# Differential attention in one fp32r kernel: V as the stationary operand, two query blocks moving, square sums by one-column products

## The diff under test

- `av` works on a pair of blocks: the stationary operand is a high or low part of V (128 keys by 128 features), the moving one the transposed maps of two blocks (256 columns). It has 24 matmuls of 256 columns per pair; before, a block had 8 of 256 and 8 of 128. The output has the features on partitions.
- Since queries are now columns, the division by the first map's sum is made on the map: ScalarE scales `probs_a` by `1/sum` (`scale`), and `combine` waits for it. `o_part`, `o_sum` and `o_square` go; `o_evac` copies and squares the 256 columns of a pair, and `square_sums` sums over features by two products with a column of ones.
- The reciprocal norms are spread by eight transposes of a broadcast column (`o_rows`), and VectorE multiplies (`o_norm`); GpSimd's multiplication and ScalarE's `o_copy` go.
- VectorE's order becomes factors(g+1), bias(g+2), combine(g+1), low part(g). The projections come 24 and 12 matmuls in turn, 24 where `av` follows, and 6 of them are put before the transposes of a head's first block.
- VectorE's low parts for the output projection (`o_lo`) move from the last head's blocks behind them.

```diff
-        o_t = at("o_head", AR + 31, [P, 2, CH, P])
+        o_f = at("o_head_T", AR + 31, [P, 2, SEQ])
...
-        aT = at("att_T", AR + 63, [P, 2, 2, CH, P], F32R)
-        o_p = at("o_part", AR + 79, [P, 2, P])
-        junk = at("square_out", AR + 80, [P, P])
+        aT = at("att_T", AR + 63, [P, 2, CH, 2, P], F32R)
+        o_sq = at("o_squares", AR + 79, [P, 2 * P])
...
-        QM = 18
-        O_STD, O_STEP = 2, 4
+        NQPAIR = NB // 2
+        QPAIRS = CH // 2
+        O_STD, O_RSTD, O_ROWS = 1, 2, 3
 
         def qkv_range(g):
 
-            lo, hi = min(max(QM * (g + 1), 0), 144 * (ATT_HEADS - 1)), min(max(QM * (g + 2), 0), 144 * (ATT_HEADS - 1))
+            lo, hi = (min(36 * (i // 2) + 24 * (i % 2), 144 * (ATT_HEADS - 1)) for i in (g + 1, g + 2))
             cut = hi // 24 * 24
...
+        def square_sums(pe, p):
+            h, i = p // QPAIRS, p % QPAIRS
+            pe.wait_ge(s_on, p + 1)
+            for x in range(2):
+                o = 256 + 8 * (h % 2) + 2 * i + x
+                mm = pe.matmul(pG[:, 0, o:o + 1], o_sq[:, x * P:(x + 1) * P], ones[:, 0:1], start=True, stop=True,
+                               skip_group_check=True)
+            mm.then_inc(s_oms, 1)
...
-            def av(g):
-                h, i = g // CH, g % 2
-                pe.wait_ge(s_aTl, g + 1)
+            def av(p):
+                h = p // QPAIRS
+                pe.wait_ge(s_aTl, 2 * p + 2)
                 pe.wait_ge(s_vl, h + 1)
-                if g >= 1:
-                    pe.wait_ge(s_on, g)
-                o = pG[:, 0, 256 * i:256 * i + 256]
+                if p >= 1:
+                    pe.wait_ge(s_on, p)
+                if h:
+                    pe.wait_ge(s_osd, h)
                 for c in range(CH):
-                    pe.matmul(o, aT[:, i, 0, c], v_hl[:, h % 2, c], start=(c == 0), stop=False, skip_group_check=True)
-                    mm = pe.matmul(o[:, 0:P], aT[:, i, 1, c], v_hl[:, h % 2, c, 0], start=False, stop=(c == CH - 1),
-                                   skip_group_check=True)
+                    for x, (v, a) in enumerate(((0, 0), (0, 1), (1, 0))):
+                        mm = pe.matmul(pG[:, 0, 0:256], v_hl[:, h % 2, c, v], aT[:, a, c].rearrange("p s q -> p (s q)"),
+                                       start=(c == 0 and x == 0), stop=(c == CH - 1 and x == 2), skip_group_check=True)
                 mm.then_inc(s_av, 1)
...
-            def o_step(h):
-                pe.wait_ge(s_of, h + 1)
-                step(lambda c: o_t[:, h % 2, c], s_oT, s_oe, h + 1)
+            def o_rows(h):
+                pe.wait_ge(s_ors, h + 1)
+                step(lambda c: o_rs[:, h % 2, c:c + 1].to_broadcast([P, P]), s_oR, s_of, h + 1)
...
                 if g >= 0:
+                    if g % CH == 0 and g:
+                        first = min(lo + 6, hi)
+                        piece(lo, first)
+                        lo = first
                     pe.wait_ge(s_a, g + 1)
                     step(lambda c: E0[:, g % 3, c * P:(c + 1) * P], s_aT, s_aTl, g + 1)
-                if at_end:
-                    piece(lo, cut)
-                    lo = cut
-                if g >= 1:
-                    av(g - 1)
                 piece(lo, hi)
+                if g >= 2 and g % 2 == 0:
+                    square_sums(pe, g // 2 - 1)
+                if g >= 1 and g % 2:
+                    av(g // 2)
                 if g >= 0 and g % CH == CH - 1 and g + 1 < NB:
                     v_step((g + 1) // CH)
-                if g >= CH and g % CH == O_STEP:
-                    o_step(g // CH - 1)
-            av(NB - 1)
+                if g >= CH and g % CH == O_ROWS:
+                    o_rows(g // CH - 1)
...
+            def scale(g):
+                act.wait_ge(s_r, 2 * g + 2)
+                act.activation(E0[:, g % 3], E0[:, g % 3], ACT.Copy, scale=inv[:, g % 8, 0:1]).then_inc(s_asc, 1)
+
             def a_hi(g):
                 act.wait_ge(s_aT, g + 1)
                 if g >= 2:
-                    act.wait_ge(s_av, g - 1)
-                act.activation(aT[:, g % 2, 0], pG[:, 1].rearrange("p (c q) -> p c q", c=CH), ACT.Copy).then_inc(s_aTh, 1)
...
-            def o_part(g):
-                act.wait_ge(s_av, g + 1)
...
-                act.activation(o_p[:, i], pG[:, 0, 256 * i + P:256 * i + 2 * P], ACT.Copy, scale=inv[:, g % 8, 0:1]
-                               ).then_inc(s_op, 1)
-
-            def o_square(g):
-                h, b = g // CH, g % CH
...
-                act.activation(junk[:], o_t[:, h % 2, b], ACT.Square, accum_out=o_ss[:, h % 2, b:b + 1]).then_inc(s_osq, 1)
+                    act.wait_ge(s_av, g // 2)
+                act.activation(aT[:, 0, :, g % 2], pG[:, 1].rearrange("p (c q) -> p c q", c=CH), ACT.Copy).then_inc(s_aTh, 1)
+
+            def o_evac(p):
+                h, i = p // QPAIRS, p % QPAIRS
+                act.wait_ge(s_av, p + 1)
+                if h >= 2 and i == 0:
+                    act.wait_ge(s_os, 16 * (h - 1))
+                act.activation(o_f[:, h % 2, 256 * i:256 * i + 256], pG[:, 0, 0:256], ACT.Copy)
+                if p >= 1:
+                    act.wait_ge(s_oms, p)
+                act.activation(o_sq[:], pG[:, 0, 0:256], ACT.Square).then_inc(s_on, 1)
...
             def o_std(h):
-                act.wait_ge(s_osq, CH * (h + 1))
-                act.activation(o_sd[:, h % 2], o_ss[:, h % 2], ACT.Sqrt, bias=eps[:, 0:1], scale=1.0 / P).then_inc(s_osd, 1)
+                act.wait_ge(s_oms, QPAIRS * (h + 1))
+                o = 256 + 8 * (h % 2)
+                act.activation(o_sd[:, h % 2], pG[:, 0, o:o + 8], ACT.Sqrt, bias=eps[:, 0:1], scale=1.0 / P
...
+            scale(0)
             for g in range(-1, NB):
                 e = ended(g)
+                if 0 <= g < NB - 1:
+                    scale(g + 1)
+                if g >= 2 and g % 2 == 0:
+                    o_evac(g // 2 - 1)
                 if g >= 0:
                     a_hi(g)
...
-                if g >= 2:
-                    o_square(g - 2)
-                if g >= 1:
-                    o_part(g - 1)
+                if g > CH and g % CH == O_STD:
+                    o_std(g // CH - 1)
...
-            def combine(g):
+            def factors(g):
                 s8 = g % 8
                 dve.wait_ge(s_pe, 2 * g + 2)
                 dve.reciprocal(inv[:, s8], sums[:, s8]).then_inc(s_r, 1)
                 dve.wait_ge(s_r, 2 * g + 1)
-                dve.scalar_tensor_tensor(ratio[:, s8, 0:1], sums[:, s8, 0:1], nlam[:, 0:1], inv[:, s8, 1:2], ALU.mult,
-                                         ALU.mult).then_inc(s_r, 1)
-                dve.wait_ge(s_r, 2 * g + 2)
-                dve.scalar_tensor_tensor(E0[:, g % 3], E1[:, g % 2], ratio[:, s8, 0:1], E0[:, g % 3], ALU.mult, ALU.add
+                dve.tensor_tensor(ratio[:, s8, 0:1], nlam[:, 0:1], inv[:, s8, 1:2], ALU.mult).then_inc(s_r, 1)
+
+            def combine(g):
+                dve.wait_ge(s_asc, g + 1)
+                dve.scalar_tensor_tensor(E0[:, g % 3], E1[:, g % 2], ratio[:, g % 8, 0:1], E0[:, g % 3], ALU.mult, ALU.add
                                          ).then_inc(s_a, 1)
...
-            def o_sum(g):
-                h, b, i = g // CH, g % CH, g % 2
-                dve.wait_ge(s_op, g + 1)
-                if h >= 2 and b == 0:
-                    dve.wait_ge(s_oT, h - 1)
-                dve.scalar_tensor_tensor(o_t[:, h % 2, b], pG[:, 0, 256 * i:256 * i + P], inv[:, g % 8, 0:1], o_p[:, i],
-                                         ALU.mult, ALU.add).then_inc(s_on, 1)
+                dve.tensor_tensor(aT[:, 1, :, g % 2], pG[:, 1].rearrange("p (c q) -> p c q", c=CH),
+                                  aT[:, 0, :, g % 2].bitcast(F32), ALU.subtract).then_inc(s_aTl, 1)
 
...
+            def o_norm(h):
+                dve.wait_ge(s_oR, h + 1)
+                dve.scalar_tensor_tensor(o_f[:, h % 2], o_f[:, h % 2], nlam[:, 4:5], pG[:, 1], ALU.mult, ALU.mult
+                                         ).then_inc(s_of, 1)
...
             for g in range(-1, NB):
                 e = ended(g)
+                if 0 <= g < NB - 1:
+                    factors(g + 1)
                 if 0 <= g < NB - 2:
                     add_bias(g + 2)
+                if 0 <= g < NB - 1:
+                    combine(g + 1)
                 if g >= 0:
                     a_lo(g)
                 if e and e[1] < 2:
                     kq_lo(*e)
-                if 0 <= g < NB - 1:
-                    combine(g + 1)
-                if g >= 1:
-                    o_sum(g - 1)
                 if e and e[2]:
                     split_lo(dve, U_ATT + 3 * e[0] + e[1] + 2)
                 if g >= 0 and g % CH == CH - 1 and g + 1 < NB:
                     v_lo((g + 1) // CH)
-                if g >= CH and g % CH == O_STD:
+                if g >= CH and g % CH == O_RSTD:
                     o_rstd(g // CH - 1)
-                if g > NB - CH:
```

(99 more changed lines are left out.)

## The computation

```python
def block(args):                       # one block of 128 queries, all heads
    qi, i = args
    ...
    sc = jnp.einsum('bqhmd,bkhmd->bhmqk', qi, k).astype(f32) * scale + bias[None, :, None]
    p = jax.nn.softmax(sc, axis=-1)
    a = p[:, :, 0] - lam * p[:, :, 1]
    return jnp.einsum('bhqk,bkhe->bqhe', a.astype(v.dtype), v)

o = lax.map(block, (qb, jnp.arange(nblk)))
o = jnp.moveaxis(o, 0, 1).reshape(bsz, s, H, 2 * dh)
o = rmsnorm(o, subln) * (1.0 - lam_init)          # over the 128 features of a head
return o.reshape(bsz, s, H * 2 * dh) @ w_o
```

## Where the time went without the edit

| | before |
|---|---|
| time, median of 3 (lowest to highest) | 2942.62 us (2939.34 to 2947.57) |
| profiled execution: time / span | 2938.1 / 2936.4 us |
| TensorE busy | 2843.2 us, 97% |
| VectorE busy | 1923.5 us, 66% |
| ScalarE busy | 1162.8 us, 40% |
| mean granted TensorE clock | 0.984 |
| attention blocks in the trace | about 1563 to 2125 us of the span |

### Its profile

One profiled execution on the slowest core, in us unless ns is written; L12 is line 12 of the kernel. 1 busy time (PEld: TensorE's weight loads), 2 busy tenths in 40 slices (PEclk: granted clock), 3 DMA queues, 4 the chain that ended last, 5 costly groups with the idle time before them and its releaser, 6 DMA issues.

```text
span 2936.4 us, 34427 instructions
## 1 busy us (share of the span) xinstructions
PE 2843.2 (97%) x13489; PEld 2265.8 (77%) x13489; DVE 1923.5 (66%) x2492; ACT 1162.8 (40%) x1708; POOL 442.9 (15%) x323
## 2 busy tenths in 40 slices
PE   8999999999999999999999999999799999999999
PEld 6767778767678888877757888888676888887887
DVE  6548866646687666755577677766727866666254
ACT  2223325214343333424245655555614433334342
POOL 0420011460003323202000000000000232222010
PEclk7999999999999999999999999999899999999999
DMA  6344465025232222476540111111133222226453
GB/s 216 110 136 150 157 212 194 29 96 190 84 97 86 79 86 79 147 228 194 170 142 22 43 43 43 43 43 44 64 101 100 87 87 86 81 70 200 137 157 116
DMA packets 361686, 326.60 MB, mean 111 GB/s; under 512 B 11501, under 2 KB 319182, under 8 KB 361486
## 3 DMA queue, kind: packets, MB, share of 16 engines
q1 hardware_dynamic: 348486, 271.61, 29.6%
q0 software_dynamic: 12000, 48.61, 4.5%
q10 hardware_dynamic: 1040, 4.19, 0.4%
HBM read 263.88 MB, written 68.35 MB: 113 GB/s over the span
## 4 chain that ended last, share of the span: by engine, by line
PE 89%; DVE 6%; ACT 2%; DMA 1%; issue 1%; POOL 1%; SPq 0%; ACTq 0%; DVEq 0%; POOLq 0%
PE psum_gemm L1952 20%; PE psum_misc L1952 18%; PE psum_gemm L2398 8%; PE psum_gemm L216 6%; PE psum_gemm L217 6%; PE psum_gemm L220 6%; PE psum_misc L2462 3%; PE psum_gemm L2483 3%; PE psum_gemm L2471 3%; PE psum_gemm L318 2%; PE psum_misc L216 2%; PE psum_misc L217 2%; PE psum_misc L220 2%; DVE mix_out L285 1%; PE psum_misc L1435 1%
## 5 line engine op out<-in xcount | busy, mean ns | idle before, releaser
L216 PE MATMUL psum_gemm<-h_hi,w_hi 128*128 128x512 f32 x816 | 329.2, 403 | 12.4 <-DVE h_lo L401 8.7
L217 PE MATMUL psum_gemm<-h_lo,w_hi 128*128 128x512 f32 x816 | 318.2, 390 | 0.0
L198 ACT ACTIVATE w_hi<-w_raw 128x1024 fp32r<-128x1024 f32 x93 | 97.8, 1056 | 456.0 <-PE psum_gemm L220 321.3
L1877 DVE TENSOR_TENSOR ring_lo<-piece_raw,ring_hi 128x512 fp32r<-128x512 f32 x192 | 138.8, 731 | 207.9 <-ACT ring_hi L1871 207.6
L220 PE MATMUL psum_gemm<-h_hi,w_lo 128*128 128x512 f32 x816 | 251.4, 389 | 0.0
L203 DVE TENSOR_TENSOR w_lo<-w_raw,w_hi 128x1024 fp32r<-128x1024 f32 x93 | 119.0, 1284 | 156.4 <-ACT w_hi L198 156.4
L1871 ACT ACTIVATE ring_hi<-piece_raw 128x512 fp32r<-128x512 f32 x192 | 112.9, 593 | 250.3 <-PE psum_misc L1952 211.2
L1952 PE MATMUL psum_misc<-h_hi,ring_hi 128*128 128x512 f32 x512 | 200.6, 392 | 0.5 <-DVE ring_lo L1877 0.5
L216 PEld LDWEIGHTS psum_gemm<-h_hi,w_hi 128*128 128x128 f32 x816 | 153.1, 188 | 61.9 <-issue 20.7
L1952 PE MATMUL psum_misc<-h_hi,ring_lo 128*128 128x512 f32 x512 | 199.4, 389 | 0.0
L1952 PE MATMUL psum_misc<-h_lo,ring_hi 128*128 128x512 f32 x512 | 199.2, 389 | 0.0
(11 more groups left out here) (422 smaller groups left out, 6791.7 us busy)
## 6 DMA issues: line engine op xcount, KB each, us to landing
ada_w<-in_w_ada SPq DMA_DIRECT2D x28, 1024.0 KB, 5.5
w_raw<-in_f_w_up SPq DMA_DIRECT2D x52, 512.0 KB, 4.8
ffn_act_scratch<-gate_act SPq DMA_DIRECT2D x42, 512.0 KB, 2.6
piece_raw<-in_f_w_down SPq DMA_DIRECT2D x80, 256.0 KB, 3.1
piece_raw<-ffn_act_scratch SPq DMA_DIRECT2D x80, 256.0 KB, 2.9
pair_raw<-in_f_w_up SPq DMA_DIRECT2D x36, 512.0 KB, 5.1
w_raw<-in_e_w_in SPq DMA_DIRECT2D x29, 512.0 KB, 4.5
x_scratch<-x_res SPq DMA_DIRECT2D x3, 4096.0 KB, 12.6
```

Of the source, the lines that this page charges most:

```text
L198: act.activation(w_hi[:, s], w_raw[:, s], ACT.Copy).then_inc(s_hi, 1)
L216: pe.matmul(o, wh, rh[:, k, c], start=(k == 0), stop=False)
L217: pe.matmul(o, wh, rl[:, k, c], start=False, stop=False)
L1877: dve.tensor_tensor(Al[:, idx % 7, 0:n], src, Ah[:, idx % 7, 0:n].bitcast(F32), ALU.subtract).then_inc(s_wl, 1)
```

## Forecast, written ahead of the run

The prediction took TensorE at full clock to bound the kernel, except in the last head. It summed 18 us (product), 4 us (early projection matmuls) and 8 us (last head) to 30 us saved, and forecast 2914 us, range 2898 to 2936.

## Measured

Slower: a run takes 1.0% more time than it did.

The changed kernel takes 2973.70 us (median of 4, 2972.05 to 2977.80) against 2942.03 us (median of 4, 2939.34 to 2947.57): ratio 1.0103, 95% interval 1.0086 to 1.0120. It is 31.7 us slower; 2914 us was forecast.

The account below looks back on a forecast made before the run.

Parts of the forecast that it names:

- TensorE sets the pace, so what it saves is saved: Attention before the last head: TensorE is busy 148.08 of 150 us, so its savings, some 18 us, shorten the kernel.
- The product's price: Product with V, per pair of blocks: 24 matmuls of 256 columns take about 2.9 us, removing 0.8 to 0.9 us.
- The fear that 256 columns cost 0.17 us each: Product with V: 24 matmuls at a 0.17 us step take 4.1 us, 0.3 us more per pair.
- The one-column products: Sums over features per pair: two products with their weight loads give back about 0.2 us, net 0.6 to 0.7 saved.
- The six matmuls ahead of a head's first transposes: Start of a head: six projection matmuls cover a short wait there, perhaps 4 us in all.
- The last head: From about 2052 us, no projection filling: less VectorE work draws blocks closer, saving 8 of 13.8 us of TensorE waits.
- The other side: Product and 12-matmul iterations: dearer matmuls and TensorE waiting for VectorE, about 1 us per pair; 2970 us, slower 0.06.

## Looking back

### Why the prediction was wrong

**The main cause.** TensorE is idle in the first seven heads by about 29 us more, and its work there is cheaper by only 8 to 11 us; the stretch grew by 20.6 us, from 494.3 to 514.9. The pair's product is issued as one block of 3 us behind a whole piece of projections, so that two projection groups that write the same 512 columns of the accumulator follow each other with nothing between them, and VectorE's results come too late at the seams. TensorE's waits in 475 us of the first heads went from 5.2 to 34.2 us: 18.2 us at the group changes (about 2 us each for k, 0.69 us each for v), 10.1 us for the maps' low part at the end of a head, 5.5 us for the new multiplication with the norms. That the place of the product carries a price is shown on the kernel before: with nothing else changed but the product moved behind the whole piece of projections, it took 3048.56 us, 110 us more. The changed kernel pays it too: without the scaling, with the old filling of 18 and VectorE's old order it took 3016.47 us, 78 us more than the kernel before, with 39.2 us of waits at group changes in 475 us. What is left of the change there is the pair's product with its place, the norm's new steps and the six early matmuls. The filling of 24 and 12, which leaves half as many uncovered group changes, brings that to 2971.37 us, 26 us above the kernel before as measured beside it (2945.21 us); VectorE's new order and the scaling make up the small rest to 31.7 us.

Taken alone in the kernel before, the filling of 24 and 12 cost 41 us (2980.16 us) and VectorE's new order 39 us (2984.21 us). So the costs don't add up: what an edit costs depends on what the others leave uncovered.

**"TensorE sets the pace, so what it saves is saved": this step failed.** The forecast read TensorE 148.08 of 150 us busy and VectorE 106.94 of 150, and took the difference as slack. The 97 to 99% were the result of an order in which each result of VectorE had some TensorE work in front of its use. After the change VectorE is less busy (96.81 of 150 us) and TensorE waits over six times as long for the others. An average share says nothing of whether a result is there when the in-order queue comes to it.

**The product's price was right.** Forecast were 2.9 us for 24 matmuls; the trace has a step of 0.124 us and 2.97 us per pair (1809.93 to the next instruction at 1812.90), against 3.7 to 3.8 us before (1.89 us per block, to the next instruction). The fear that 256 columns cost 0.17 us each was wrong.

**The one-column products were mis-sized.** They were put at 0.2 us per pair. They take 0.43 us (1799.07 to 1799.50) and are recorded as four matmuls; their operands are plain float32, and no run shows whether that is the reason. So 0.3 to 0.4 us per pair and not 0.6 to 0.7 are saved, 8 to 11 us in 28 pairs and not 18. (The forecast's sum of 30 us would also give 2912.6 us and not 2914.)

**The six matmuls ahead of a head's first transposes worked.** They were to save 4 us; the 5.2 us of waits for V's low part are gone from the seven heads. A new wait of 5.5 us took their place: the spread norms sit in the buffer that the next transposes need until VectorE has multiplied.

**The last head went the other way.** 8 us were to be saved, 12.8 us were lost. TensorE's waits there are 28.3 us in all in place of 19.1, and the rest goes with a granted clock of 0.75 in place of 0.88. VectorE's load did fall, but the pair's product now stands directly behind its own second block's low part with no projection to cover it. The changed kernel in the last head:

```profile
2119.90 1.06 PE L2479 MATMUL psum_gemm<-ident,probs_a 128*128 128x128 f32 x8 [0.67 <-DVE att_T L2671]
2124.81 5.49 PE L2493 MATMUL psum_gemm<-att_T,v_split 128*128 128x256 f32 x24 [3.85 <-DVE att_T L2671]
```

There are five such waits, 21.1 us, and after them the 24 matmuls take 4.59 to 5.49 us in place of 3.03. With the product issued one iteration later this stretch took 78.3 us and not 82.4; the other 8.7 us over the kernel before are not settled by a run of their own. Without the scaling and with VectorE's old order it took 76.0 us.

**The other side was named, in part for the right reason.** The forecast's strongest rival, at 2970 us, rested on two things: dearer matmuls, which don't exist, and TensorE waiting for VectorE in the iterations with 12 projection matmuls, about 1 us per pair. That TensorE waits by over 1 us per pair is what the trace shows, 34.2 us in 475 us, but not where the rival put it: 28.3 us of it fall in the iterations with 24 projection matmuls, inside the piece or between it and the product, and only the 5.5 us for the norms in one with 12. Slower was given a chance of 6%.

**What didn't matter in the changed kernel.** Scaling the map on ScalarE, 1.15 us per block: without it, so with the division by the first map's sum left out, it took 2974.41 us. Issuing the product one iteration later: 2973.80 us. Both together: 2968.56 us. With no scaling and VectorE's old order, 2971.37 us.

**What stays open.** No run put the product back between the groups in the changed kernel. It was not tried: the product needs both low parts of its pair, `att_T` holds only one pair, and the other half of that part of the accumulator is taken by the product's own output and the square sums. Putting it there would not save all of the wait for k either: in the changed kernel's trace the low part that the product needs ends at 1806.35 us, 1.3 us after the group of projections did. With VectorE's new order alone, the kernel before waits 19.6 us at group changes although its product stands between the groups. So the 18.2 us are read from the changed kernel's trace, and how much of them another place of the product would save is not shown. That such places cost time is shown by the kernel before, and by the run with 18 per block (39.2 us there against 14.6 with 24 and 12), which changes the evenness of the filling too.

The Trainium skill, "Perfetto Trace Analysis", section "Optimizing Tensor Performance", Matmuls, says that independent matmul groups should rotate through different PSUM banks so that the evacuation of one overlaps the next one's matmuls. The trace agrees with the reason given: groups that write the same columns wait about 2 us for k as soon as nothing stands between them, and before, the product's 1.9 us covered the evacuation. That rotation would remove the wait, no run here shows.

### What to carry to other kernels

Where independent groups must share one accumulator, the work between them is a buffer: before you batch, move or lengthen such work, ask of each seam what will now cover the evacuation. Read an engine at 98% as the sum of seams that happen to be covered, and check each dependent engine's time from its input to the moment its result is asked for, per iteration and for the shortest one, not its share of busy time. Batching two blocks saved TensorE 0.3 to 0.4 us per pair here; such a saving pays only if the pair's result can be asked for as late after its inputs as a single block's was.

### What the runs showed of the hardware

- A fp32r matmul of 256 columns with a new stationary operand steps 0.124 us in a row of 24, one of 512 columns 0.229 us. In the kernel before, one of 256 and one of 128 columns took 0.23 us together, which leaves an estimated 0.11 us for the one of 128 if the other cost 0.124: half the columns were hardly cheaper.
- A plain float32 product of one column is recorded twice; two of them took 0.43 us, as much as three and a half fp32r matmuls of 256 columns.
- A wait of 2.06 us between long busy stretches left the clock at its full 2.4 GHz (512 columns step 0.23 us behind it); after one of 3.00 us the 512-column matmul steps 0.43 us in place of 0.23, which is the lower level, 1.2 GHz. So the 60.8 us of waits in the run with the product behind its piece came with a clock of 0.93, and the stage of seven heads grew by 105 us (494.3 to 599.6). The Trainium skill, "TensorE: Matmul & The Clock Gate", Part 1, describes such a gate with these two levels that follows how busy the array was; these rows agree. The length of the one wait does not settle it: in the run with 18 per block and the pair's product, a 512-column matmul behind the 2.97 us waits for k took 0.63 us three times and 0.40 us three times.
